# A two-block model on eight cores: long tiles taken from the end, loads moved onto columns that are already multiplied, and z tiles set among the chunk states

**Trace summary.** One profiled execution on the slowest core, in us unless ns is written; L12 is line 12 of the kernel. 1 busy time (PEld: TensorE's weight loads), 2 busy tenths in 40 slices (PEclk: granted clock), 3 DMA queues, 4 the chain that ended last, 5 costly groups with the idle time before them and its releaser, 6 DMA issues. The chain is left out here.

```text
span 1770.3 us, 21825 instructions; the slowest of 8 cores (1749.2 to 1770.3 us)
## 1 busy us (share of the span) xinstructions
PE 1607.4 (91%) x8713; PEld 1340.2 (76%) x8713; DVE 1023.2 (58%) x1527; ACT 589.0 (33%) x916; POOL 284.9 (16%) x303
## 2 busy tenths in 40 slices
PE   2999999999999979899997898988999887679997
PEld 2788886577777759788886787877888776569996
DVE  4655622147978306543442685988999468445454
ACT  4632212211111107443431453332333372344333
POOL 0111010101010104011211353021111265000000
PEclk9999999999999999899998999999999898889999
DMA  8823334245544240534323442212311760535551
GB/s 240 265 76 109 74 65 111 92 166 179 172 155 160 76 170 1 167 118 132 115 88 105 145 131 74 75 60 83 122 72 66 231 228 19 160 131 183 193 193 74
DMA packets 98612, 224.79 MB, mean 127 GB/s; under 512 B 28152, under 2 KB 52744, under 8 KB 93504
## 3 DMA queue, kind: packets, MB, share of 16 engines
q1 hardware_dynamic: 83536, 176.63, 31.6%
q0 software_dynamic: 14976, 46.77, 8.1%
HBM read 185.61 MB, written 37.76 MB: 126 GB/s over the span
## 5 line engine op out<-in xcount | busy, mean ns | idle before, releaser
L113 PE MATMUL fc_ps<-fc_x_hi,fc_w_hi 128*128 128x512 f32 x768 | 306.4, 399 | 10.3 <-DVE fc_x_lo L126 10.3
L113 PE MATMUL fc_ps<-fc_x_lo,fc_w_hi 128*128 128x512 f32 x768 | 300.9, 392 | 0.0
L113 PE MATMUL fc_ps<-fc_x_hi,fc_w_lo 128*128 128x512 f32 x768 | 300.7, 391 | 0.0
L113 PE MATMUL mc_ring<-m_h,mc_w_hi 128*128 128x512 f32 (+1 forms) x960 | 263.9, 364 | 18.8 <-DVEq L2298 9.8
L2293 DVE SCALAR_TENSOR_TENSOR mc_acc<-mc_ring,mc_taps,mc_acc 128x488 f32<-128x488 f32 (+2 forms) x324 | 216.6, 668 | 16.4 <-DVEq L2298 6.9
L113 PEld LDWEIGHTS mc_ring<-m_h,mc_w_hi 128*128 128x128 f32 x960 | 173.6, 194 | 50.2 <-DVE mc_w_lo L126 9.6
L113 PEld LDWEIGHTS fc_ps<-fc_x_hi,fc_w_hi 128*128 128x128 f32 x768 | 145.3, 189 | 68.8 <-issue 37.1
L113 PE MATMUL mc_ring<-m_h,mc_w_lo 128*128 128x512 f32 (+1 forms) x480 | 173.7, 362 | 0.0
L113 PEld LDWEIGHTS fc_ps<-fc_x_hi,fc_w_lo 128*128 128x128 f32 x768 | 145.3, 189 | 31.2
L113 PEld LDWEIGHTS fc_ps<-fc_x_lo,fc_w_hi 128*128 128x128 f32 x768 | 145.5, 190 | 28.8
L113 PE MATMUL ff_psg<-ff_h_hi,ff_wg_hi 128*128 128x256 f32 x352 | 100.3, 285 | 5.7 <-DVE ff_h_lo L126 4.3
(11 more groups left out here) (374 smaller groups left out, 3158.1 us busy)
## 6 DMA issues: line engine op xcount, KB each, us to landing
m_place<-in_w_ada_dram SPq DMA_DIRECT2D x24, 1024.0 KB, 6.4
m_shared<-in_w_mix_dram SPq DMA_DIRECT2D x40, 512.0 KB
ff_wg<-in_w_gate_dram SPq DMA_DIRECT2D x22, 512.0 KB, 4.5
ff_wg<-in_w_up_dram SPq DMA_DIRECT2D x22, 512.0 KB, 5.5
ff_wd<-in_w_down_dram SPq DMA_DIRECT2D x22, 512.0 KB, 3.5
mc_xc<-s_xbc SPq DMA_DIRECT2D x17, 640.0 KB, 7.1
s_xbc<-mc_acc POOLq DMA_DIRECT2D x40, 256.0 KB, 2.6
m_place<-in_x_dram SPq DMA_DIRECT2D x16, 512.0 KB, 8.4
```

The lines of the kernel that those rows point to most:

```text
L113: mm = nc.tensor.matmul(to, left[x], right[y], start=(first and p == 0), stop=(last and p == 2))
```

**Timings so far.**

| | before |
|---|---|
| median of the runs shown | 1770.26 us (1766.99 to 1786.31, 3 runs) |
| profiled execution, its own time | 1771.98 us |
| its span on the slowest core (core 0) | 1770.3 us |
| spans of the eight cores | 1749.2 to 1770.3 us |
| TensorE busy in that span | 1607.4 us (91%) |
| VectorE, ScalarE, GpSimd busy | 58%, 33%, 16% |

**Computes.**

```python
def mixer_inputs(h, w_in, conv_w, conv_b, rows, row_len, full):
    p = h @ w_in
    u_f, z, rest = p[..., :F_WIDTH], p[..., F_WIDTH:XBC_OFF], p[..., XBC_OFF:]
    xbc = jax.nn.silu(conv_rows(rest[..., :CONV_DIM], conv_w, conv_b, rows, row_len))   # 7 taps along a row of 64
    dt_raw = rest[..., CONV_DIM:]
    return u_f, z, xbc[..., :768], xbc[..., 768:1280], xbc[..., 1280:], dt_raw          # x, B, C

def ssd_scan(xdt, dA, Bm, Cm, h0, with_output):        # once forward, once backward
    ...
    a_cs = jnp.cumsum(aq, axis=2)                      # chunks of 128 positions
    st = jnp.einsum('bcsgn,bcsgr,bcsgrp->bcgrpn', Bq, jnp.exp(a_end[:, :, None] - a_cs), xq)   # state of each chunk
    ...
```

**Modification.**

1. The long tiles take their blocks from the end: context, then positions 1536 to 2047, and so on down to 0 to 511. The chunks are turned in the same direction (15 down to 2, then 1).
2. The loads for the chunk part no longer wait for the end of the last long tile. Chunks 0 and 1 go to places in a tile `late` that does not lie over `h` (it is later `w_raw` and `y`, and `x` of the feed-forward stage) and wait for the context block's product and store. `dc` and `decay` lie over the last positions of `h` and wait for the second product of the last long tile. The three other places (`over_h`) wait for its fourth. There are 5 places up to chunk 9, and 3 from chunk 10 on, since the two in `late` are then needed for `y` and `w_raw`.
3. The loads of own x, B, C, of `skip` and `gain`, of `y` and of `w_raw` move to later chunks (behind 8, 9, 11 and 12, 13 and 14). The exponentials start three chunks later (`grow_at`) and two chunks later (`fall_at`, `reach_at`).
4. Three z tiles (`SOLID`) stay ahead of the chunk part, with the turns of chunks 0 and 1 between them; the other three stand among the states of chunks 1, 2 and 3, in a bank of their own.

```diff
-    long_blocks = [(L, LC)] + [(n * NB, NB) for n in range(LB)]
+    long_blocks = [(L, LC)] + [(n * NB, NB) for n in range(LB - 1, -1, -1)]
...
-    NX = 4
+    NX, APART = 5, 2
...
-    order = [TILES, TILES + 1, *range(OWN_CH, TILES), OWN_CH - 1]
+    order = [TILES, TILES + 1, *range(TILES - 1, OWN_CH - 1, -1), OWN_CH - 1]
...
+    SOLID = 3
+    late_gate = {1 + n: GATES + n for n in range(SOLID, ZT)}
+    late_gate = {i - SOLID: item for i, item in late_gate.items()}
...
+        grow_at = {4 + p: p for p in range(PARTS)}
+        between_at = {5 + p: p for p in range(PARTS)}
+        fall_at = {6 + p: p for p in range(OWN_CH * H2 // SUB)}
+        reach_at = {8 + p: p for p in range(OWN_CH * SG)}
...
+        def place_of(i):
...
+            return i % NX if i < 2 * NX else APART + (i - 2 * NX) % (NX - APART)
...
-            sp.wait_ge(proj, first[GATES])
+            last = GATES - 1
             for i, c in enumerate(order):
...
-                if i >= NX:
-                    sp.wait_ge(chunk_turned, i - NX + 1)
+                before = [x for x in range(i) if place_of(x) == place_of(i)]
+                if before:
+                    sp.wait_ge(chunk_turned, before[-1] + 1)
+                elif i >= APART:
+                    sp.wait_ge(proj, first[last] + LB)
+                else:
+                    sp.wait_ge(proj, first[last] + 1)
                 if c >= TILES:
-                    stored_up_to(first[GATES - 1] + 1)
-                elif c >= OWN_CH:
-                    stored_up_to(first[GATES - 1] + 2 + c * P // NB)
+                    stored_up_to(first[last] + 1)
+                else:
+                    stored_up_to(first[last] + 1 + LB - c * P // NB)
...
-                if i == NX - 1:
+                if i == APART - 1:
+                    sp.wait_ge(proj, first[last] + 2)
                     sp.dma_start(dc[:, :, :], d["s_decay_cols"].rearrange("c p x -> p c x")).then_inc(dc_in, 16)
...
-            for i in range(len(items)):
+            for i in range(GATES + SOLID):
                 item(i)
...
-            turn(0)
+                if i in (GATES, GATES + 1):
+                    turn(i - GATES)
             for j, (i, c, kind) in enumerate(jobs):
-                if j == 0 or jobs[j - 1][0] != i:
+                if i and jobs[j - 1][0] != i:
                     if i + 1 < len(order):
                         turn(i + 1)
+                    if i in late_gate:
+                        item(late_gate[i])
                 states(j)
```

More of the change, by code:

```diff
@@ L1845, in _, with mixer_columns_and_carried_states @@
                 mm.then_inc(mixed, 1)
-def mixer_columns_and_carried_states(nc, d, h, wt, spare, dt_raw, weights, decay_totals, hf, hb, own, ident, ones):
+def mixer_columns_and_carried_states(nc, d, h, wt, spare, dt_raw, weights, decay_totals, hf, hb, late, own, ident, ones):
     ZT = SW // P
@@ L2073, in turn @@
             def turn(i):
-                pe.wait_ge(chunk_in[i % NX], 16 * (i // NX) + 16)
+                pe.wait_ge(chunk_in[place_of(i)], 16 * sum(1 for x in range(i + 1) if place_of(x) == place_of(i)))
                 if i == 0:
@@ L2087, in states @@
                 if j < 2:
-                    pe.wait_ge(free, first[-1])
+                    pe.wait_ge(free, first[GATES] + SOLID)
                 else:
@@ L2172, in _ @@
             gate(*last)
-            for i in range(GATES, len(items)):
+            for i in range(GATES, GATES + SOLID):
                 centre(i, 0)
-                if i + 3 < len(items):
-                    split(i + 3)
-            nc.scalar.preload_act_table(ACT.Exp)
-            keep(0)
+                if i + SOLID < len(items):
+                    split(i + SOLID)
+                if i < GATES + 2:
+                    keep(i - GATES)
             for i in range(len(order)):
-                if i + 1 < len(order):
+                if 1 <= i and i + 1 < len(order):
                     keep(i + 1)
+                if i in late_gate:
+                    centre(late_gate[i], 0)
+                    if i == max(late_gate):
+                        nc.scalar.preload_act_table(ACT.Exp)
                 if i in grow_at:
@@ L2411, in _ @@
                                         over(weights[:, c, hs, None], (P, HEADS, HD)), ALU.mult).then_inc(weighted, 1)
+            for i in range(GATES + 1):
+                for n in range(len(blocks[i])):
+                    store(i, n)
+                if i == 0:
+                    distances_backward()
+            weigh(0)
+            store(GATES + 1, 0)
+            weigh(1)
+            store(GATES + 2, 0)
+            for j, (i, c, kind) in enumerate(jobs):
+                if j >= 2:
+                    weigh(j)
+                if i in late_gate and j == last_job[i]:
+                    store(late_gate[i], 0)
                 if i in reach_at and j == last_job[i]:
```

61 lines of the change are left out of this document (31 added, 30 removed).

**Estimate beforehand.** TensorE with holes was taken as the path. States starting earlier and a chunk part without the DMA wait end at 1461.8 instead of 1472.5: gain 10.7, rounded to 10.5, 1770.3 to 1759.8 us; range 1752.5 to 1768.

**After the run.** Faster: a run takes 0.52% less time than it did.

| | before | with the change |
|---|---|---|
| median of all runs | 1773.31 us (17 runs, from 1766.99) | 1761.43 us (17 runs, from 1756.61) |
| ratio to before | 1 | 0.9948, 95% interval 0.9927 to 0.9968 |
| execution with a profile | 1771.98 us, slowest core 0 | 1777.45 us, slowest core 6 |

A forecast was written before the change was run, and what follows sets the result against it.

The forecast's parts named there:

- The first `keep` and the idle time: Before the states: first `keep` right behind ScalarE's rounding, at 1391.9; TensorE idle 4.2 us ahead of turn 1.
- turn 1 takes 2.2, [...] the z tile runs low till about 1399.2: Behind the idle time: low clock for turn 1 and the z tile, first states at 1400.6; without it 2.5 us earlier.
- The chunk part: States from 1400.6, the first pair ending at 1403.2, to the last states' end at 1461.8, against 1472.5 before.
- 4.24 each: Chunks 6 and 7: bound by ScalarE, with `keep`, the large exponential and six small ones, 4.24 us each.
- two are bare, some 1 us each: Chunk part: of four meetings of GpSimd's weighings with VectorE's bounding, two aren't hidden, some 1 us each; bounds 0 to 4.
- I take 0, with 1.6 us to spare: Load of chunk 10, first behind the columns: there at 1437, turn about 1438, no cost; bounds 0 and 6.9 us.
- The 20 us in it: Time assumed from issuing the columns, about 1417, to the landing of chunk 10, as long as before.
- three places bind: Rival, chance 0.2: load stall returns at the tenth chunk and again at 12 to 14; price 6.9, gain 3.6, 1766.7 us.
- one of the prediction's signs of being wrong: Chunk 10 or 12 to 14 loads late, z silus waiting for long-tile stores, or low clock over 6 us in chunk part.
- The other rivals: Stores among the decays (0.1, 1763 us); slower, clock stays low (0.04, 1792 us); no gain (0.04, 1770 us).
- Better covered: Rival, chance 0.2: clock stays up, meetings cost nothing, ScalarE-bound chunks overlap; gain 16 to 18, 1753.5 us.
- what the change saves on core 0 is saved until another core becomes the slowest: Whole kernel: core 0 is slowest at 1770.3 us and no core waits for another, so its saving counts.

The follow-up runs named there:

- experiment 2: The changed kernel with all six z tiles ahead of the states, none among them; ratio to before 0.9964, stage median 76.5 us.
- experiment 9: The changed kernel with all six z tiles ahead and `skip` and `gain` loaded behind chunk 4; median time 1818.74 us (kernel before: 1822.85), stage median 73.4 us.
- experiment 7: The changed kernel with the decays' small exponentials two chunks later, from chunk 8 instead of 6; ratio to before 0.9935, stage median 73.2 us.
- experiment 4: The kernel before with only the order of long-tile blocks and chunks reversed; ratio to before 1.0007, stage median 81.35 us.
- experiment 5: The kernel before with `skip` and `gain` loaded behind chunk 9 instead of chunk 4; ratio to before 1.0008, stage median 83.5 us.
- (1): The changed kernel with chunk and decay loads waiting for the end of the last long tile again; ratio to before 0.9969, stage median 76.4 us.
- experiment 6: The changed kernel with the third z tile ahead of turn 1 instead of behind it; ratio to before 0.9903, stage median 69.15 us.
- experiment 3: The changed kernel with `skip` and `gain` loaded behind chunk 4 instead of chunk 9; ratio to before 0.9893, stage median 72.35 us.

**Why the prediction held, and where it missed.**

**The first `keep` and the idle time.** Worked out: `keep` at 1391.3 (1391.9 less 0.6), idle 4.2 ahead of turn 1. Measured: 1391.29 and 4.33. The 8.96 us of waiting for a store went. These steps were right.

**The low clock behind it.** Half right. I took 2.2 us for turn 1 and a z tile at the low level for about as long again. After the same idle time of 4.22 to 4.33 us, turn 1 took 1.53 on core 3, 1.94 and 2.06 on cores 6 and 7, and 2.36 or 2.37 on the other five; the first states came 7.4 to 8.6 us behind `keep`, where I had 8.7. Core 3: 1398.91 against 1400.0. The window of the turn and the z tile behind it shows a clock between the levels:

```profile
1392.70:1397.00 4.30, 4.30 (x25) 4.30 (x26) 1.54 (x2) 2.38 (x3) 3.98 (x3) 0.60 1.01 408
```

The step "turn 1 takes 2.2, [...] the z tile runs low till about 1399.2" was over-sized. Turn 1 and the z tile together were put at 6.7 us; they took 5.6 on core 3, 5.4 on core 0, where turn 1 alone took 2.36, and 6.5 on core 5.

**The chunk part.** Worked out from the first states to the end of the last: 61.2 us. Measured: 60.46 to 60.57 on seven cores, 62.61 on core 4. Up to chunk 5 the steps add to 25.2 in both. From chunk 6 to 13 it is 26.9 where I had 27.7, and inside that the sizes are others. ScalarE's `keep` in steps 6, 7 and 8 stands at 1425.50, 1429.92 and 1434.17, 4.42 and 4.25 apart against 4.24 forecast. But TensorE, which had some time in hand, took 6.9 us for chunks 6 and 7 together, from 1424.09 to 1431.02, where I had 8.5. The meetings of weighing and bounding don't stand alone on two chunks: the states from chunk 7 to chunk 10 are 3.8 to 3.9 us apart (1429.48, 1433.25, 1437.16, 1441.07), with 1.17, 0.69, 0.35 and 1.28 us of idleness ahead of them, and only then 2.5 to 3.1. Chunks 8 to 13 took 20.0 us, where I had 17.2 and 2 for the meetings. So the steps "4.24 each" and "two are bare, some 1 us each" both had wrong sizes, 1.6 too much and 0.8 too little, and the sum came out near since one made good half of the other.

**The loads.** "I take 0, with 1.6 us to spare" at chunk 10: it was 2.4 on core 3. But this load is issued at 1425.49, behind turn 7, and not at about 1417, and it took 7.6 us, as the chunk load ahead of the columns took 7.5: it was hardly held at all, since the columns had landed at 1430.9. That the term came out at 0 is in part luck. The 20 us in it are not what the rows say: from the issue of the columns, 1406.51, to the turn of the chunk behind them, 1431.43, it is 24.9, which would have put chunk 10 some 4 us late. What saved it is that `gain` landed after 14.1 to 15.5 us on the eight cores, where it took 16.9 to 21.2 before. The rival "three places bind" showed on one core of eight here, core 4 with 2.3 us ahead of the turns of chunks 14 and 15; so on that core one of the prediction's signs of being wrong, a load of 12 to 14 that lands after its turn is due, was there. The rival's stall at chunk 10 came on all cores in experiment 2, but experiment 9 shows that the columns make that one and not the places; on chunks 10 to 15 five cores waited in experiment 7. The other rivals didn't show. The store issued at 1379.19 landed in 9.9 us, in time for its slot, where the earlier trace rows has 14.3; the clock stayed at 1.00 in the states, through idle times of up to 1.28 us. "Better covered" came true by a part, some 2 us on core 0, but by the shorter fall of the clock and not by its absence.

**The sum.** On its own core the forecast was too small: a stage of 74.4 us worked out (84.9 less 10.5), 72.1 measured on core 0, so a gain of 12.8. Of the 2.3 that it missed, 1.3 lie between the first `keep` and the first states (7.4 us on core 0, 8.7 worked out) and 0.7 in the chunk part. The time gained less, 9.2, and the step that failed is "what the change saves on core 0 is saved until another core becomes the slowest": it is passed at once. The stage of core 0 was the longest of eight in the execution that I read; in the 30 other executions of the kernel before counted above, core 0 was the slowest in four, and each of the other cores in one to seven. So the gain to forecast was that of the middle core, 9.2, and not that of core 0. On the measured medians two errors, +2.3 and −3.6, leave the 1.3 us between 10.5 and 9.2. That the forecast came so near is in part luck, as they have opposite signs; and with an interval from 5.7 to 12.9 us the ratio alone could not have told them.

**Where the gain comes from** is not one thing. The order by itself gives 0 (experiment 4), late columns alone nothing, or a loss of 1.9 us on the stage (5). With the loads late the stage is 76.4 us, still 5.1 below before (1): that is what the earlier `keep`, the moved z tiles and the fifth place bring together without early loads. The early loads bring the other 4.0, all of it on the cores where turns 0 and 2 would wait long. And while the columns stand behind chunk 9, the z tiles among the states keep 4.1 us of the gain from going at chunk 10 (2, 9). Two things weren't tried: the earlier `keep` as the only edit of the kernel before, and four places instead of five. Their own shares stay open.

**What to carry to other kernels.**

A stall behind a slow small transfer moves with it, and it goes only when what stands behind it in the queue has time: here independent work set between its consumers did as well as moving the columns ahead. When an edit closes a wait, look at the largest idle time that is left and at which finished inputs could fill it; one z tile moved by one place made the stage another 3 us shorter. With cores that don't wait for each other, work out the gain from the median of the cores' stage lengths, as the slowest core of one execution may just have had the longest waits there, as core 0 had here.

**What the runs showed of the hardware.**

VectorE's four `tensor_scalar` of 128x12 took 0.40 us together before (on core 0, alone) and 2.96 with the change (core 3). There they ran beside two weighings of GpSimd, from 1400.61 to 1403.98:

```profile
1400.61 3.37 POOL L2434 TENSOR_TENSOR mc_xw<-mc_chunk_rows,m_weights 128x768 f32<-128x768 f32 x2 [1.04 <-PE mc_ring L2474]
```

```profile
1401.13 2.96 DVE L2390 TENSOR_SCALAR mc_minus_a<-m_dc 128x12 f32<-128x12 f32 x4
1404.00 0.94 DVE L2357 TENSOR_TENSOR m_hf<-m_hf,mc_ring 128x768 f32<-128x768 f32 x1
```

The first of the four took 1.445 us and ended with the first weighing, the third 1.446 and ended with the second; the two others took 0.158 and 0.163. The Trainium skill, SBUF — State Buffer, section Who interferes with whom, says that `tensor_scalar` can enter a mode of VectorE that uses the port pair shared with GpSimd, and that then whoever issues first has the pair for the whole instruction while the other is blocked; the trace agrees. The second weighing lost nothing (1.47 us, as the one at 1407.12); the first took 1.93, and `mc_w_lo`, a `tensor_tensor` of VectorE, ran beside it until 1401.21. On core 3 it cost TensorE nothing: no states waited for the carry that follows at 1404.00.

The clock doesn't fall equally soon behind an idle time of the same length: turn 1 took from 1.53 to 2.37 us after 4.22 to 4.33 us of idleness. In experiment 6 it kept 1.28 after 1.40 to 1.61 on all cores. An idle time of 2.26 soon behind one of 1.61 brought the low clock for the pair of states on core 3 (4.73 where 2.84 is the full speed), and one of 2.06 behind 1.61 on core 5 did not.

The columns of single numbers were slow to land in each place that they were tried in. Over the eight cores `gain` landed after 14.1 to 15.5 us with the change, behind chunk 9; after 15.0 to 19.8 in experiment 2 and 12.9 to 17.4 in experiment 5, also behind chunk 9; after 19.1 to 21.4 in experiment 3 and 16.9 to 21.2 before, behind chunk 4. The chunk load issued next in the same queue landed 1.5 to 5.2 us after `gain` in all of these, on no core ahead of it. What differed was how soon it was needed.
